# Engine orders and fused operations in the recurrence and output stages of a hybrid encoder layer

### Which function is being tuned?

```python
h = einsum('btd,de->bte', x, w_in) + b_in        # x: (2, 8192, 1024), nine groups of 512 columns
q_a, k_a, v_a, g_a, q_h, z_fwd, z_bwd, i_h, g_h = split(h)
o_a = neighbourhood_attention(q_a, k_a, v_a, rpb) * silu(g_a)
# per direction (bwd on flipped tokens), 4 heads of 128 channels:
f = lb + (1 - lb) * sigmoid(z);  k = 1 - f
S_t = diag(f_t) S_(t-1) + k_t outer i_t;  o_t = S_t^T q_t
o_h = o_fwd + o_bwd
o_h = o_h * rsqrt(mean(o_h**2, per head) + 1e-6) * gain * silu(g_h)
y = concat(o_a, o_h) @ w_out + b_out
r = alpha * x + y
out = (r - mean(r)) * rsqrt(var(r) + 1e-5) * ln_gain + ln_bias
```

### Which lines change?

Each direction has its own loop, and each engine an order of its own in it. In both, ScalarE computes the gates of unit n+2 ahead of the decay exponentials of unit n+1. VectorE scans before the products in the forward direction, and between the state and the products in the backward one; there it also forms the gated output of unit n-1 in the step after, at the end of the order. The gate's third exponential and the exponential of the root of the norm become one: VectorE adds half the logarithm of the mean square to the logarithm of the gate (addlog), ScalarE takes one exponential of the sum. The output tile's halves lie in neighbouring banks; one residual operation of 1,024 columns serves both, and the next tile's matmuls wait for it. The shift of the norm is made by ScalarE in two small operations in place of one of VectorE. The sums of every group are kept in a wider tile, so nothing is copied on from group to group. The state product moves to another bank in the backward direction.

```diff
-    BKV, BY1 = PV[0][:, 0, :], PV[0][:, 1, :]
+    BY = PV[0]
+    def bkv(n):
+        return PV[0][:, 0, :] if n < 20 else BV
...
+    TOT = [[A(f"tot{d}{h}", [128, 41], F32, at=4 * C_ID + 192 * (4 * d + h)) for h in range(4)] for d in range(2)]
...
             def vblk(T):
+                b = 1 if T in (1, 3) else 0
...
+                if T < 2:
+                    e.wait_ge(*rel[b])
+                else:
+                    e.wait_ge(S["vvh"], T if T > 4 else T - 1)
+                block8(PR[b][:, :], lambda k: XT[:, T // 4, k, (T % 4) * 128:(T % 4) * 128 + 128], lambda k: W[0][:, k, :], S["pvh"])
...
+            def ytile(k):
+                if k == 0:
+                    e.wait_ge(S["bout"], 16)
+                    e.wait_ge(S["wo0"], 16)
+                    e.wait_ge(S["wo1"], 16)
+                    e.wait_ge(S["vst"], 80)
+                e.wait_ge(S["voh"], 4 * (k // 4 + 1))
+                if k > 0:
+                    e.wait_ge(S["vr"], k)
...
+            for n in range(-2, 20):
+                z, o = n + 2, n - 1
+                zblk(z)
+                if n >= 0:
+                    tmat(n)
+                    vblk(4 + n)
+                else:
+                    vblk(2 * n + 4)
+                    vblk(2 * n + 5)
+                if o >= 0 and unit(o)[3]:
+                    omat(o)
+                if z < 20 and unit(z)[3]:
+                    qhblk(z)
+                if n >= 0:
+                    kvmat(n)
+            for n in range(20, 45):
                 z, o, k = n + 2, n - 1, n - 29
+                bo = 20 <= o < 40 and unit(o)[3]
                 if z < 40:
                     zblk(z)
+                if o < 40 and unit(o)[3]:
+                    omat(o)
+                if bo:
+                    ghblk(o)
+                if n < 40:
+                    tmat(n)
+                if bo:
+                    ytile(k)
...
+            def fgate(z):
+                d, g, h, local = unit(z)
+                x = X[z % 2][:, 1:513]
+                e.wait_ge(S["pz"], z + 1)
+                if z >= 2:
+                    e.wait_ge(S["vke"], z - 1)
+                e.activation(out=x, in_=BZ, func=AF.Exp, scale=-1.0, bias=dc(D_NZ + 4 * d + h)).then_inc(S["ae"], 1)
+                e.wait_ge(S["ae"], z + 1)
+                e.activation(out=x, in_=x, func=AF.Ln, bias=dc(D_ONE)).then_inc(S["al1"], 1)
+                e.wait_ge(S["al1"], z + 1)
+                e.activation(out=SIG[z % 2][:, :], in_=x, func=AF.Exp, scale=-1.0).then_inc(S["asg"], 1)
+                e.wait_ge(S["asg"], z + 1)
+                e.activation(out=x, in_=SIG[z % 2][:, :], func=AF.Ln, scale=dc(D_OML + 4 * d + h), bias=dc(D_LB + 4 * d + h)).then_inc(S["alf"], 1)
+            def decay(u):
+                d, g, h, local = unit(u)
+                e.wait_ge(S["vsu"], u + 1)
+                e.activation(out=X[u % 2][:, 1:513], in_=Y1[u % 2][:, :], func=AF.Exp, scale=-1.0 if d == 0 else 1.0).then_inc(S["akx"], 1)
+                if local:
+                    e.wait_ge(S["akx"], u + 1)
+                    e.activation(out=Y1[u % 2][:, :], in_=Y1[u % 2][:, :], func=AF.Exp, scale=1.0 if d == 0 else -1.0).then_inc(S["aqx"], 1)
...
+            def square(o):
+                x = loc(o) - 16
+                e.wait_ge(S["vo"], x)
+                if x > 1:
+                    e.wait_ge(S["vad"], x - 1)
+                else:
+                    e.wait_ge(S["pO"], 16)
+                e.activation(out=RS[:, :], in_=O32[o % 2][:, :], func=AF.Square).then_inc(S["asq"], 1)
+            def ogate(o):
+                _, g, h, _ = unit(o)
+                x = loc(o) - 16
+                e.wait_ge(S["pg"], x)
+                if x > 2:
+                    e.wait_ge(S["voh"], x - 2)
+                e.activation(out=GE[o % 2][:, :], in_=BQ, func=AF.Exp, scale=-1.0, bias=dc(D_NG + h)).then_inc(S["age"], 1)
+                e.wait_ge(S["age"], x)
+                e.activation(out=GE[o % 2][:, :], in_=GE[o % 2][:, :], func=AF.Ln, bias=dc(D_ONE)).then_inc(S["agl"], 1)
+            def meansq(o):
+                x = loc(o) - 16
+                e.wait_ge(S["pSS"], x)
+                e.activation(out=RS[:, :], in_=BA, func=AF.Ln, scale=1.0 / 128.0, bias=dc(D_RE)).then_inc(S["alns"], 1)
+            def oscale(o):
+                x = loc(o) - 16
+                e.wait_ge(S["vad"], x)
+                e.activation(out=GE[o % 2][:, :], in_=GE[o % 2][:, :], func=AF.Exp, scale=-1.0).then_inc(S["ags"], 1)
+            def moments(k):
+                v = MV[k % 2]
+                e.wait_ge(S["vag"], k + 1)
+                e.activation(out=v[:, 14:15], in_=v[:, 13:14], func=AF.Ln, bias=dc(D_LE)).then_inc(S["alnv"], 1)
+                e.activation(out=v[:, 16:17], in_=v[:, 12:13], func=AF.Identity, scale=-1.0).then_inc(S["amn"], 1)
+                e.wait_ge(S["alnv"], k + 1)
+                e.activation(out=v[:, 14:15], in_=v[:, 14:15], func=AF.Exp, scale=-0.5).then_inc(S["arsv"], 1)
+                e.wait_ge(S["arsv"], k + 1)
+                e.wait_ge(S["amn"], k + 1)
+                e.activation(out=v[:, 15:16], in_=v[:, 16:17], func=AF.Identity, scale=v[:, 14:15]).then_inc(S["anm"], 1)
+            def rnorm(k):
+                v = MV[k % 2]
+                e.wait_ge(S["anm"], k + 1)
+                e.activation(out=LNB[k % 4][:, :], in_=LNB[k % 4][:, :], func=AF.Identity, scale=v[:, 14:15], bias=v[:, 15:16]).then_inc(S["arn"], 1)
+            for n in range(-2, 20):
+                z, u, o = n + 2, n + 1, n - 1
+                fgate(z)
+                if n >= 0:
+                    ket(n)
+                if u >= 0:
+                    decay(u)
+                if o >= 0 and unit(o)[3]:
+                    ofevac(o)
+                if z < 20 and unit(z)[3]:
+                    qevach(z)
+            for n in range(20, 46):
                 z, u, o, k = n + 2, n + 1, n - 1, n - 30
-                here = 0 <= n < 40
-                if 0 <= u < 40:
-                    d, g, h, local = unit(u)
...
+                bo = 20 <= o < 40 and unit(o)[3]
+                if z < 40:
+                    fgate(z)
+                if n < 40:
+                    ket(n)
+                if u < 40:
+                    decay(u)
+                if o == 19:
+                    ofevac(o)
+                if bo:
+                    square(o)
+                    ogate(o)
+                    moments(k)
+                if bo:
+                    meansq(o)
+                    oscale(o)
+                    rnorm(k)
...
-                e.wait_ge(S["vps"], n + 1)
-                if d == 0:
-                    e.tensor_copy(out=tt[:, 0:1], in_=tt[:, 8:9]).then_inc(S["vca"], 1)
-                else:
-                    e.tensor_copy(out=tt[:, 8:9], in_=tt[:, 0:1]).then_inc(S["vca"], 1)
+            def kprod(u):
+                e.wait_ge(S["akx"], u + 1)
+                if u >= 2:
+                    e.wait_ge(S["pT"], u - 1)
+                    if loc(u - 2) > 0:
+                        e.wait_ge(S["pA"], loc(u - 2))
+                e.scalar_tensor_tensor(out=KE[u % 2][:, :], in0=SIG[u % 2][:, :], scalar=1.0, in1=X[u % 2][:, 1:513],
+                                       op0=ALU.subtract, op1=ALU.mult).then_inc(S["vke"], 1)
+                e.scalar_tensor_tensor(out=QE[u % 2][:, :], in0=QS[:, g - 1, h, :], scalar=dc(D_NOML + 4 * d + h), in1=Y1[u % 2][:, :],
+                                       op0=ALU.mult, op1=ALU.mult).then_inc(S["vqe"], 1)
...
+            def osum(o):
+                _, g, h, _ = unit(o)
+                x = loc(o) - 16
+                e.wait_ge(S["pO"], loc(o))
+                if x > 2:
+                    e.wait_ge(S["voh"], x - 2)
+                e.tensor_tensor(out=O32[o % 2][:, :], in0=BO, in1=OF[:, g - 1, h, :], op=ALU.add).then_inc(S["vo"], 1)
+            def addlog(o):
+                x = loc(o) - 16
+                e.wait_ge(S["alns"], x)
+                e.wait_ge(S["agl"], x)
+                e.scalar_tensor_tensor(out=GE[o % 2][:, :], in0=RS[:, :], scalar=0.5, in1=GE[o % 2][:, :],
+                                       op0=ALU.mult, op1=ALU.add).then_inc(S["vad"], 1)
+            def ogated(o):
+                _, g, h, _ = unit(o)
+                x = loc(o) - 16
+                e.wait_ge(S["ags"], x)
+                e.scalar_tensor_tensor(out=GE[o % 2][:, :], in0=BQ, scalar=cc(C_GH + h), in1=GE[o % 2][:, :],
+                                       op0=ALU.add, op1=ALU.mult).then_inc(S["vgt2"], 1)
+                e.wait_ge(S["vgt2"], x)
+                if 4 - g >= 2 and h == 0:
+                    e.wait_ge(S["pY"], 4 * (3 - g))
+                e.scalar_tensor_tensor(out=OH[(4 - g) % 2][:, h, :], in0=O32[o % 2][:, :], scalar=cc(C_GAIN + h), in1=GE[o % 2][:, :],
+                                       op0=ALU.mult, op1=ALU.mult).then_inc(S["voh"], 1)
+            def resid(k):
+                v, b = MV[k % 2], LNB[k % 4]
```

(156 more changed lines are left out.)

193 lines of the change are left out of this document (15 added, 178 removed).

### What did one profiled run look like?

How to read it: one execution, slowest core, us unless ns; L and a number is a source line. 1 busy time by engine, 2 the same in 40 slices (tenths; PEclk the granted TensorE clock), 3 DMA queues, 4 the chain that set the end, 5 groups by cost and what they waited for, 6 DMA issues and landing times.

```text
span 662.2 us, 11921 instructions; the slowest of 8 cores (656.2 to 662.2 us)
## 1 busy us (share of the span) xinstructions
PE 516.9 (78%) x3488; PEld 242.8 (37%) x3488; DVE 475.9 (72%) x840; ACT 422.7 (64%) x679; POOL 194.3 (29%) x142
## 2 busy tenths in 40 slices
PE   0889699889987667888888875676887879787791
PEld 0334244445444323444444432233333333343230
DVE  1223068998989866777777776687789888888572
ACT  2345387787876345776777765688877677765331
POOL 6000003221222310033222230021105644456577
PEclk9989899999998798999999998688899798798796
DMA  9999939520315840000000009001101122112233
GB/s 134 155 184 183 199 89 184 112 104 9 113 58 120 124 68 1 1 1 1 1 2 1 2 1 187 6 1 64 65 2 63 65 96 97 65 64 97 96 132 123
DMA packets 29663, 50.81 MB, mean 77 GB/s; under 512 B 1440, under 2 KB 23584, under 8 KB 29472
## 3 DMA queue, kind: packets, MB, share of 16 engines
q0 software_dynamic: 19808, 17.83, 19.8%
q1 hardware_dynamic: 9792, 32.22, 14.3%
HBM read 56.86 MB, written 8.39 MB: 99 GB/s over the span
## 4 chain that ended last, share of the span: by engine, by line
ACT 27%; PE 23%; DVE 22%; issue 16%; DMA 5%; POOL 3%; ACTq 1%; DVEq 1%; another core or an unknown queue 1%; POOLq 0%
PE pr L215 11%; DMA xt<-xT 5%; ACT y L622 4%; DVE y L774 4%; PE ps L215 4%; ACT sig L624 3%; ACT x L620 3%; ACT x L626 3%; DVE rb L721 2%; DVE p L713 2%; PE pr L448 2%; ACT x L582 2%; PE pv L289 2%; DVE y L789 2%; ACT px L546 2%
## 5 line engine op out<-in xcount | busy, mean ns | idle before, releaser
L215 PE MATMUL ps<-xt,w 128*128 128x512 bf16 x576 | 149.4, 406 | 0.2 <-ACT x L620 0.2
L215 PE MATMUL pr<-xt,w 128*128 128x512 bf16 x384 | 94.3, 393 | 4.8 <-DMA w<-w_in 4.8
L934 POOL TENSOR_TENSOR rb<-tg,rb 128x512 f32<-128x512 f32 x16 | 30.3, 1895 | 186.5 <-DVE rb L721 186.5
L215 PEld LDWEIGHTS ps<-xt,w 128*128 128x128 bf16 x576 | 54.7, 103 | 62.9 <-issue 15.2
L980 POOL TENSOR_TENSOR s<-yr,cm 128x384 bf16<-128x384 f32 x32 | 26.5, 828 | 166.8 <-DVE yr L819 166.8
L215 PE MATMUL pr<-w,xs 128*128 128x512 bf16 x160 | 39.4, 411 | 21.8 <-DMA w<-w_in 17.2
L995 POOL TENSOR_TENSOR lnb<-lnb,lnp 128x1024 f32<-128x1024 f32 x16 | 41.2, 2577 | 50.7 <-ACT lnb L653 50.7
L721 DVE RECIPROCAL rb<-pv 128x256 f32<-128x256 f32 x32 | 55.8, 1745 | 0.0
L976 POOL TENSOR_SCALAR s<-yc,cm 128x128 bf16<-128x128 f32 x32 | 39.0, 1219 | 54.6 <-ACT cm L590 54.6
L215 PEld LDWEIGHTS pr<-xt,w 128*128 128x128 bf16 x384 | 35.1, 100 | 47.8 <-issue 12.9
L546 ACT ACTIVATE px<-ps 128x928 f32<-128x928 f32 (+1 forms) x48 | 46.5, 970 | 7.9 <-PE ps L265 7.9
(11 more groups left out here) (112 smaller groups left out, 1074.6 us busy)
## 6 DMA issues: line engine op xcount, KB each, us to landing
stg<-tab SPq DMA_DIRECT2D x12, 896.0 KB, 5.1
w<-w_in POOLq DMA_DIRECT2D x8, 1024.0 KB, 14.5
lnb<-xN SPq DMA_DIRECT2D x16, 512.0 KB, 3.4
out<-lnb SPq DMA_DIRECT2D x16, 512.0 KB, 2.6
xt<-xT POOLq DMA_DIRECT2D x4, 1024.0 KB, 30.0
xt<-xT POOLq DMA_DIRECT2D x4, 512.0 KB, 11.7
w<-w_out POOLq DMA_DIRECT2D x2, 1024.0 KB, 15.1
vx<-vx SPq DMA_DIRECT2D x16, 120.0 KB
```

What stands on the lines that cost most here:

```text
L215: ins = e.matmul(out, lhsT=lhs(k), rhs=rhs(k), start=(k == 0), stop=(k == 7))
L934: e.tensor_tensor(out=RB[u % 2][:, :], in0=TG[u % 3][:, :], in1=RB[u % 2][:, :], op=ALU.mult).then_inc(S["gpr"], 1)
```

### How long did it take before?

| | |
|---|---|
| median of 3 runs | 665.3 us (665.03 to 668.91) |
| the profiled execution: time, span of its slowest core | 663.77 us, 662.2 us |
| TensorE, VectorE, ScalarE, GpSimd busy, share of the span | 78%, 72%, 64%, 29% |
| 340 to 360 us (forward steps): TensorE, VectorE, ScalarE busy, granted clock | 17.37, 15.97, 15.40 of 20 us, 1.00 |
| 440 to 460 us (backward steps without output tiles) | 14.89, 16.03, 16.81 of 20 us, 0.83 |
| 500 to 600 us (backward steps with output tiles) | 80.73, 89.21, 72.09 of 100 us, 0.89 |
| mean of one: scan L776, key product L850, L878, norm's exponential L650 | 1.243, 0.877, 0.616, 0.630 us |

### What was predicted before the run?

Forward, a loop through the engines set the pace; backward, VectorE's busy time; at the end, TensorE and VectorE alternating. Gains of 12, 5, 9 and 4 us less 3 lost gave 27, less 3 for collisions: 641 us, range 629 to 654.

### What happened to the run time?

New time over old: 1.035, so slower.

The change made the kernel slower: 690.22 us in the median (688.03 to 710.44) against 665.16 us; ratio 1.035, 95% interval 1.030 to 1.040. The prediction was 641 us. The highest time is an execution in which one die ran at a lower granted clock, and it is not in the ratio.

What follows compares the result with a forecast made beforehand.

Steps and rivals of the forecast that it cites:

- Forward steps of 6.9 us instead of 7.67: Forward loop: without ScalarE's 1.65 us wait for VectorE's scan, a step takes about 6.9 us; 12 us in some 16 steps.
- the shorter steps at the ends: Shorter steps at both ends of the forward direction: perhaps 5 us more gained.
- The shorter steps at the other end: Far end of the forward direction: its part of the perhaps 5 us gained in shorter steps at both ends.
- Backward steps with tiles at 12.7 us: Backward steps with output tiles: 12.7 us expected instead of 13.67, so 0.9 us in 10 steps, 9 us.
- The steps ahead of the tiles: Six backward steps ahead without tiles: 0.6 us gained in each, 4 us.
- VectorE's list: Backward steps with tiles: VectorE, busy about 90%, loses operations of 0.62, 0.15 and some 0.1 us.
- The lower clock: Second half: TensorE's clock stays low, each step 1 to 2 us longer, 675 us; slower by over 1% had 0.05.
- Joined residual loses 3 us over the last five tiles: At the end: TensorE and VectorE alternate, 5.3 us a tile against 4.81; 3 us lost over five tiles.
- Common exponential, about 1 us of standing a unit: Backward direction: ScalarE loses one 0.63 us exponential but stands about 1 us between the logarithm and the common exponential.

### Why was the prediction wrong?

The main cause is the order of the work in the backward direction. With the three engines' backward orders put back and every fused operation kept, the kernel took 665.0 us instead of 690.2, against 665.2 before the change. The new orders close rounds: ScalarE, TensorE and VectorE wait for each other in a ring, and the ring is longer than any engine's own work. The second cause is the joined residual: split into halves again, and nothing else, the kernel took 681.3 us. With both put back it took 659.1 us. I had predicted 641 us.

- **Forward steps of 6.9 us instead of 7.67, 12 us won in some 16 steps, and 5 more in the shorter steps at the ends: right in kind, the sum too large.** The steps took 7.05 us. From the first to the last forward scan the time fell from 142.5 to 130.3 us, 12.2 us, and that is the whole direction with its shorter first steps (they gave 2.4 us). Only the last link was another: ScalarE now waits 0.8 to 1.2 us for TensorE's gate product. No kernel had the forward order put back, so its share against the other edits of that loop is not shown.
- **The shorter steps at the other end, where the backward units begin: wrong.** The early backward steps went from 6.5 to 9.2 us, and the first six intervals between backward scans cost 12.5 us instead of gaining. I took from the diff that the gates come ahead of the decay exponentials, and did not follow that VectorE's state update now stands between the gates and the key product that the next gates wait for. The round of one such step: gates 3.0 us, key copy and state product 1.8, state update 1.8, scan and its small followers 2.0, key product 0.8, together 9.4. With the state update moved behind the products, and nothing else, the early steps fell to 8.1 us; with all orders back to 6.5.
- **Backward steps with tiles at 12.7 us, by the engines' lists: this step failed.** They took 14.6 to 16.0 us, before 13.3 to 13.8. I added up VectorE's and ScalarE's work and never followed one round through TensorE. There the sum of squares waits for a square that stands behind the gate block, the output tile stands behind the sum, the next gate product behind the tile, and the next gates wait for that product: 5.7 + 1.8 + 6.3 + 2.1 = 15.9 us in one step, 5.7 + 1.6 + 5.3 + 2.1 = 14.7 in the next. With the gate product made one step earlier, ahead of the sum of squares, and nothing else, the eight intervals took 107.7 instead of 121.1 us, and ScalarE's wait for it (27.2 us in 100) was gone. The steps ahead of the tiles, where I had 4 us won, lost 6.9 (55.7 instead of 48.8 us for five). VectorE's list was off as well: I took 0.9 us from it, and it was busy 12.9 us a step with tiles instead of 12.0, because the product that writes the gated output took 2.9 us beside GpSimd. VectorE isn't in this round, so I put none of the lost time down to that.
- **The lower clock, named as the way to the other side at 675 us: a part of the cause, through the round.** While TensorE made the sum of squares and the tile's first half its granted clock was 0.50 in the steps of 15.9 us and 0.59 to 0.67 in those of 14.7; 0.50 is the lower of its two levels, 1.2 instead of 2.4 GHz. The two took 1.8 + 4.1 and 1.6 + 3.2 us, and 0.9 + 2.1 us where the clock was full (gate product one step earlier). From these rows I estimate a round of 13.0 us at full clock, so the lower clock adds 1.7 and 2.9 us. Before the change the same work ran as slowly in every second step (1.8 + 4.1 us at 0.50), and no step was longer than 13.8 us, so it cost little or nothing there. It takes both, the order that puts TensorE's slow stretch into the round and the clock in that stretch. How the 13.4 us that the moved gate product won divide between a shorter round and the clock, which rose from 0.83 to 0.97 with it, is not shown, and neither is what made the clock rise: TensorE stood 1.7 us ahead of the sum there, and 1.4 us in the changed kernel. I gave slower by over 1% a chance of 0.05, too little for a change of three orders at once.
- **Joined residual loses 3 us over the last five tiles: right in kind, too small.** The tiles took 5.90 us (I had said 5.3, before 4.81). The residual took 1.2 us, about as I had it, but TensorE's part was 4.5 us from its first matmul to the start of the residual, not 3.9. Halves back shortened the part behind the last scan by 6.6 us; four intervals between the last tiles make 4.4 of them, and where the rest lies was not followed.
- **Common exponential, about 1 us of standing a unit: right in size, without effect.** ScalarE stood 1.0 to 1.2 us for VectorE's sum. Undoing it in the kernel with backward orders and halves back changed 659.1 to 657.6 us, within the uncertainty; in the changed kernel's own orders it was not tried.
- **The forward gain did not reach the end in full.** Even with backward orders and halves back the kernel is only 6 us faster than before the change, though its first backward scan starts 13.7 us earlier. 6.2 us are lost again ahead of the seventh scan, in the step where the two orders meet: it took 13.4 us, before 6.95, and with the orders back alone 14.0, TensorE waiting 4.6 us for the scaled states of the last forward unit. 2.8 us more went in the steps with tiles.

What stays open is how the engines' orders share the 25 us. ScalarE's old order alone in the changed kernel gave 692.9 us, nothing won. The old orders on all three, but with ScalarE's gates first as in the new one, gave 728.9. Two single moves in the changed kernel, the gate product one step earlier on TensorE and the state update behind the products on VectorE, gave 682.4 and 696.0. So the costs don't add. TensorE's and VectorE's old orders were never put back alone.

### What carries over to other kernels?

Before an order is changed in a kernel where several engines hand a unit round, write down each closed round, with what stands ahead of each link in each engine's queue, and sum along it; sums of each engine's work only bound the step from below. Where the trace grants TensorE the lower clock, take its links at that length: the sum of squares and the tile's first half took 5.9 us here instead of 3.1. An engine's order is good only together with those of the others: a block that one engine should do early needs its producer early on the other. Joining two operations that free two buffers saves an instruction and takes away the overlap of the second buffer; here a tile went from 4.81 to 5.90 us.

### What did the runs show of the hardware?

The product that writes the gated output, two operands in SBUF, took 2.79 to 2.87 us in ten of its 16 cases in the changed kernel, all of them beside GpSimd, and 0.75 in the others. VectorE and GpSimd in the changed kernel:

```profile
535.29 2.86 DVE L938 SCALAR_TENSOR_TENSOR oh<-o,cst,ge 128x512 bf16<-128x512 f32 x1
538.08 1.21 DVE L945 SCALAR_TENSOR_TENSOR lnb<-lnb,pv 128x1024 f32<-128x1024 f32 x1
...
535.26 2.35 POOL L1079 TENSOR_TENSOR lnb<-lnb,lnp 128x1024 f32<-128x1024 f32 x1 [4.56 <-ACT lnb L679]
```

GpSimd's operation began 0.03 us earlier and ended at 537.61. VectorE's ended at 538.15, 0.54 us later, as if it had done most of its 0.75 us of work only then. In the kernel before, an operation on a single column took 2.19 us at 635.81, while GpSimd worked from 635.64 to 637.98. Operations with one operand in PSUM kept their length beside GpSimd (the joined residual 1.21 us at 538.08, with GpSimd's next operation from 537.75). The Trainium skill, "SBUF — State Buffer", section "Who interferes with whom", says that a VectorE instruction with two SBUF inputs contends with a GpSimd instruction that reads SBUF; these rows agree. When the two collide is set by where the work stands in the orders: before, the gated output was written by a product that started just ahead of GpSimd's (538.19 against 538.37) and took 0.69 us in all 16 cases, and GpSimd's operation then took 2.74 us instead of 2.35. With the backward orders put back the gated output was slow in one case of 16, while the key product took 1.61 us in the mean of seven between 500 and 600 us (before the change 1.44) instead of 0.69.
